# Memory keys and values, the w_glu unit and the new token's scores computed inside the attention heads; memory probabilities turned by a matmul with a scaled identity

**Profiler page.** The page is one execution under the profiler, slowest core; times in us unless marked ns, Lnnn a source line. Parts: engine busy times, 40 slices in busy tenths (PEclk is TensorE's granted clock), DMA queues, the critical chain, the costliest instruction groups (busy, mean ns, idle before and its releaser), DMA issues. The chain is left out here.

```text
span 988.8 us, 14385 instructions; the slowest of 8 cores (969.1 to 988.8 us)
## 1 busy us (share of the span) xinstructions
PE 902.6 (91%) x5446; PEld 693.1 (70%) x5446; DVE 585.9 (59%) x961; ACT 305.7 (31%) x612; POOL 143.2 (14%) x214
## 2 busy tenths in 40 slices
PE   6989999999998999999988979999999996856897
PEld 6869888798887988888766757666566663335684
DVE  6555275573745647367787735677778853775323
ACT  6442251412314123142242210444444353041200
POOL 1136400000000000000001000221233340033000
PEclk9998999999999999999989989999999997755787
DMA  8435143351432724438174876598589315820211
GB/s 228 171 99 130 55 138 80 99 139 67 129 77 88 140 70 132 70 113 180 33 182 142 84 196 158 116 211 178 127 197 204 87 33 157 253 67 1 64 43 64
DMA packets 113613, 118.75 MB, mean 120 GB/s; under 512 B 66814, under 2 KB 82792, under 8 KB 112010
## 3 DMA queue, kind: packets, MB, share of 16 engines
q1 hardware_dynamic: 109498, 110.38, 45.3%
q10 hardware_dynamic: 2736, 4.29, 1.6%
q0 software_dynamic: 1312, 3.18, 1.4%
HBM read 84.00 MB, written 33.81 MB: 119 GB/s over the span
## 5 line engine op out<-in xcount | busy, mean ns | idle before, releaser
L1275 PE MATMUL banks<-x_hi,w_hi 128*128 128x512 f32 x488 | 196.9, 403 | 7.1 <-DVE x_lo L914 4.7
L1275 PE MATMUL banks<-x_lo,w_hi 128*128 128x512 f32 x488 | 194.4, 398 | 0.0
L1275 PE MATMUL banks<-x_hi,w_lo 128*128 128x512 f32 x488 | 194.2, 398 | 0.0
L1275 PE MATMUL banks<-w_hi,x_hi 128*128 128x390 f32 x256 | 97.5, 381 | 24.3 <-DVE x_lo L914 22.3
L1695 ACT ACTIVATE probs<-banks,negc 128x512 f32<-128x512 f32 (+7 forms) x192 | 86.4, 480 | 100.2 <-PE banks L1765 91.2
L1275 PEld LDWEIGHTS banks<-x_hi,w_hi 128*128 128x128 f32 x488 | 93.0, 191 | 30.8 <-issue 6.3
L1275 PEld LDWEIGHTS banks<-x_hi,w_lo 128*128 128x128 f32 x488 | 92.9, 190 | 22.1
L1275 PEld LDWEIGHTS banks<-x_lo,w_hi 128*128 128x128 f32 x488 | 92.9, 190 | 20.7 <-issue 0.2
L1617 DVE TENSOR_REDUCE part_max<-banks 128x1 f32<-128x512 f32 x120 | 79.9, 685 | 34.0 <-PE banks L1732 16.8
L1275 PE MATMUL banks<-w_hi,x_lo 128*128 128x390 f32 x256 | 90.9, 355 | 0.0
L1275 PE MATMUL banks<-w_lo,x_hi 128*128 128x390 f32 x256 | 90.9, 355 | 0.0
(11 more groups left out here) (372 smaller groups left out, 1422.6 us busy)
## 6 DMA issues: line engine op xcount, KB each, us to landing
x_raw<-in_x_t SPq DMA_DIRECT2D x72, 256.0 KB, 5.2
w_lo_raw<-in_w_in SPq DMA_DIRECT2D x4, 1536.0 KB, 9.8
out_v_all<-v_stage SPq DMA_DIRECT2D x32, 192.0 KB, 3.5
u_ft<-u_stage SPq DMA_DIRECT2D x24, 256.0 KB, 2.0
u_chunks<-u_ft SPq DMA_DIRECT2D x64, 96.0 KB, 4.1
k_one<-khi_t SPq DMA_DIRECT2D x24, 256.0 KB, 5.5
k_hi_lo<-khi_t SPq DMA_DIRECT2D x12, 512.0 KB, 12.5
k_hi_lo<-klo_t SPq DMA_DIRECT2D x12, 512.0 KB, 14.7
```

The lines of the kernel that those rows point to most:

```text
L1275: mm = pe.matmul(dst, lhsT, rhs, start=(k == 0 and ws is whi and xs is xhi), stop=(k == KD - 1 and ws is wlo))
```

**Timings so far.**

| what | value |
|---|---|
| median of 3 runs | 1001.06 us (996.73 to 1003.75) |
| the profiled execution's own time | 990.67 us |
| its span, slowest core | 988.8 us (cores: 969.1 to 988.8) |
| TensorE busy (matmul) | 902.6 us, 91% |
| VectorE, ScalarE, GpSimd busy | 585.9, 305.7, 143.2 us |
| last VectorE step of the last head | 823.37 us from the span's start |
| second part | 827 to 918.6 us |
| third part | 918.8 us to the end |
| TensorE busy in the second part: unit; its new-token columns; turns of the memory; sums of log f; projection; turn of the keys | 9.76; 2.38; 3.15; 1.1; 18.50; 1.12 us |

**Task.**

```python
z = einsum('bld,de->ble', rmsnorm(x, g_norm), w_in)    # q, k, v, f, gates, u, q_m
def fox_attend(q, c_q, q_pos, k, v, c_k):              # prompt, and new token on cached pages
    s = einsum('bqhd,bkhd->bhqk', q, k) * HEAD_DIM ** -0.5 + c_q - c_k
    p = softmax(where(causal, s, -inf), axis=-1)
    return einsum('bhqk,bkhd->bqhd', p, v)
def memory_kv(mem, g_mem, w_mem_kv):
    kv = einsum('bnd,de->bne', rmsnorm(mem, g_mem), w_mem_kv)
    return split(kv, 2, axis=-1)
def memory_attend(q, k, v):
    p = softmax(einsum('bqhd,bnhd->bhqn', q, k) * HEAD_DIM ** -0.5, axis=-1)
    return einsum('bhqn,bnhd->bqhd', p, v)
def out_projection(...):
    a = fox_out * silu(gate_a)
    s = gelu(ssm_y)
    s = s * sigmoid(einsum('blc,ce->ble', s, w_glu) + b_glu) * silu(gate_s)
    m = mem_out * silu(gate_m)
    return x + einsum('ble,ed->bld', concatenate([a, s, m], axis=-1), w_out)   # then rmsnorm by g_final
```

**Patch.**

- The memory tokens and `w_mem_kv` are loaded during the heads. Their squares (ScalarE, head 1), turn and the first projection (head 2), second projection and turn of the keys (head 3) run between the tiles of the heads; ScalarE takes the products out of bank 5.
- The nine wide matmuls of `w_glu` and the new token's columns run in the last head (heads count from 0 to 5); the Gelu before them moves to the end of the projection, the sigmoids behind the last head's exponentials. The gating multiplies run in the tiles of the memory attention.
- The new token's loads are issued after the scores of head 4; its products with the cached keys, its scores and row maxima run on VectorE in the last head, the maximum over partitions on GpSimd behind its last sum. The cache's pages are gathered in heads 2 to 5 in another order.
- In the second part no normalized probabilities are written: VectorE writes an identity times 1/sum (128 columns in place of 256), and the turn of the probabilities is a matmul with it. The load of `w_out` is the first thing that this part issues.

```diff
+                    if b == NTB and i == 11:
+                        act.wait_ge(s5.y_out, 3 * NTB)
+                        act.wait_ge(s5.s_out, 2)
+                        fx.gelus(act)
...
+    UNIT_TILES = (12, 15, 18)
+    PAGES_TILE, LOG_F_TILE, SCORE_TILES = 13, 21, (14, 16, 18, 20)
+    PAGES_FREE = 5
...
+        return c.bank[5 if h + 1 < NF else 0]
...
+            if h == 0:
+                mem.load(sp, a)
+            if h == 3:
+                mem.store(sp, o)
+            if h == 4:
+                sp.wait_ge(sc, NT * (h + 1))
+                mem.load_new(nc, sp, a, o)
...
+                if h == mem.TURN_HEAD and kb == POOL_TILES[0]:
+                    mem.scale(pool)
+                if h == mem.LAST_HEAD + 1 and kb == POOL_TILES[0]:
+                    pool.wait_ge(mem.copies, mem.KEYS_AT)
...
+        new.largest(pool)
...
+                if h == NF - 1 and kb == PAGES_TILE:
+                    new.later_pages(dve)
+                if h == NF - 1 and kb in SCORE_TILES:
+                    new.multiply(dve, SCORE_TILES.index(kb))
+                if h == NF - 1 and kb - 1 in SCORE_TILES:
+                    new.reduce(dve, SCORE_TILES.index(kb - 1))
+                if h == NF - 1 and kb == SCORE_TILES[-1] + 2:
+                    new.new_scores(dve)
+                if h == NF - 1 and kb == SCORE_TILES[-1] + 4:
+                    new.maxima(dve)
...
+                if h == mem.SQ_HEAD and kb in mem.SQ_TILES:
+                    mem.square(act, mem.SQ_TILES.index(kb))
+                if h == mem.TURN_HEAD and kb in mem.COPY_TILES:
+                    mem.copy_turned(act, mem.COPY_TILES.index(kb))
+                if h == mem.TURN_HEAD and kb == mem.FIRST_COPY:
+                    mem.take(act, 0)
+                if h == mem.LAST_HEAD and kb == mem.SECOND_COPY:
+                    mem.take(act, 1)
+                if h == mem.LAST_HEAD and kb == mem.KEYS_COPY:
+                    mem.take_keys(act)
...
-        mx.gelus(act)
-
-    fx.scalar = scalar
+        mx.unit_gates(act, c, mem.sig)
...
+        if h == mem.TURN_HEAD + 1:
+            pe.wait_ge(mem.copies, mem.XT_AT + 1)
+        if h == mem.LAST_HEAD + 1:
+            pe.wait_ge(mem.copies, mem.KEYS_AT)
...
+                    if h == mem.TURN_HEAD and kb in mem.TURN_TILES:
+                        if kb == mem.TURN_TILES[0]:
+                            pe.wait_ge(o_norm, h)
+                        mem.turn(pe, mem.TURN_TILES.index(kb))
+                    if h == mem.TURN_HEAD and kb in mem.FIRST_TILES:
+                        i = mem.FIRST_TILES.index(kb)
+                        mem.project(pe, 0, 2 * i, 2 * i + 2)
+                    if h == mem.LAST_HEAD and kb in mem.SECOND_TILES:
+                        i = mem.SECOND_TILES.index(kb)
+                        if i == 0:
+                            pe.wait_ge(o_norm, h)
+                        mem.project(pe, 1, 2 * i, 2 * i + 2)
+                    if h == mem.LAST_HEAD and kb == mem.KEYS_TILE:
+                        mem.turn_keys(pe)
+                    if h == NF - 1 and kb in UNIT_TILES:
+                        i = UNIT_TILES.index(kb)
+                        if i == mx.NKS - 1:
+                            pe.wait_ge(o_norm, h)
+                        mx.unit(pe, c, i)
+                    if h == NF - 1 and kb == UNIT_TILES[-1] + 1:
+                        mx.new_unit(pe, c)
+                    if h == NF - 1 and kb == LOG_F_TILE:
+                        new.later_log_f(pe)
...
+class Memory:
+    SQUARES, TURNS = 4, KD // 2
+    SQ_HEAD, TURN_HEAD, LAST_HEAD = 1, 2, 3
+    SQ_TILES = (20, 22, 24, 26)
+    TURN_TILES, COPY_TILES = (13, 15, 17, 19), (14, 16, 18, 20)
+    FIRST_TILES, FIRST_COPY = range(21, 25), 26
+    SECOND_TILES, SECOND_COPY, KEYS_TILE, KEYS_COPY = range(13, 17), 19, 21, 23
+    XT_AT, KV_AT, KEYS_AT = SQUARES + KD, SQUARES + KD + MT, SQUARES + KD + MT + 1
...
+    def load(self, sp, a):
+        sp.dma_start(self.x[:], a["mem_prompt"].rearrange("o (t p) d -> p (o t) d", p=P)).then_inc(self.in_, 16)
+        sp.dma_start(self.w[:], a["w_mem_kv"].rearrange("o (k p) n -> p (o k) n", p=P)).then_inc(self.in_, 16)
+    def load_new(self, nc, sp, a, o):
+        c, z = self.c, self.c.zs[0]
+        for j in range(2):
+            sp.wait_ge(c.z_stored[j], 16 * NSEG // 2)
+            sp.wait_ge(c.o_stored[j], 16 * (OWN_TILES // 2))
+        sp.dma_start(self.q[:], c.qm_t.rearrange("(a p) t -> p a t", p=P)).then_inc(self.new_in, 16)
+        with nc.allow_non_contiguous_dma(reason="one token"):
+            for dst, c0, w in ((self.qb, CQ, WF), (self.kb, CK, WF), (self.mq, CQM, WM)):
+                sp.dma_start(dst[:], z[c0:c0 + w].partition_broadcast(P)).then_inc(self.new_in, 16)
...
+        sp.dma_start(self.mk[:], a["cache_mem_k"].rearrange("(t p) w -> p t w", p=P)).then_inc(self.new_in, 16)
+        sp.dma_start(self.mv[:], a["cache_mem_v"].rearrange("(t p) w -> p t w", p=P)).then_inc(self.new_in, 16)
+        sp.dma_start(self.gate[:], c.gate_t[WF + WS:D].rearrange("(a p) t -> p a t", p=P)).then_inc(self.new_in, 16)
...
+    def square(self, act, n):
+        t, half = divmod(n, 2)
+        act.wait_ge(self.in_, 32)
+        act.activation(self.kv[:, n % 2], self.x[:, t, D // 2 * half:D // 2 * (half + 1)], ACT.Square,
+                       accum_out=self.square_sums[:, n:n + 1]).then_inc(self.copies, 1)
...
+    def turn(self, pe, j):
...
+        for i in range(2):
+            for t in range(self.MT):
+                k = 2 * j + i
+                tr = pe.transpose(self.c.bank[5][:, (2 * i + t) * P:(2 * i + t + 1) * P], self.x[:, t, k * P:(k + 1) * P], self.c.ident[:])
+        tr.then_inc(self.products, 1)
+    def copy_turned(self, act, j):
+        act.wait_ge(self.products, j + 1)
+        for i in range(2):
+            k = 2 * j + i
+            act.activation(self.x[:, :, k * P:(k + 1) * P], self.c.bank[5][:, 2 * i * P:2 * (i + 1) * P].rearrange("p (t q) -> p t q", q=P),
+                           ACT.Copy, scale=self.gm[:, k:k + 1]).then_inc(self.copies, 1)
+    def project(self, pe, t, k0, k1):
+        if k0 == 0:
+            pe.wait_ge(self.copies, self.XT_AT)
+        for k in range(k0, k1):
+            mm = pe.matmul(self.c.bank[5][:], self.x[:, t, k * P:(k + 1) * P], self.w[:, k, :], start=(k == 0), stop=(k == KD - 1))
+        if k1 == KD:
+            mm.then_inc(self.products, 1)
+    def take(self, act, t):
+        act.wait_ge(self.products, self.TURNS + t + 1)
+        act.wait_ge(self.scaled, 3)
+        act.activation(self.kv[:, t, :], self.c.bank[5][:], ACT.Copy, scale=self.rstd[:, t:t + 1]).then_inc(self.copies, 1)
+    def turn_keys(self, pe):
+        pe.wait_ge(self.copies, self.KV_AT)
+        for b in range(2):
+            for t in range(self.MT):
+                tr = pe.transpose(self.c.bank[5][:, b * NMEM + t * P:b * NMEM + (t + 1) * P], self.kv[:, t, b * P:(b + 1) * P], self.c.ident[:])
+        tr.then_inc(self.products, 1)
+    def take_keys(self, act):
+        act.wait_ge(self.products, self.TURNS + self.MT + 1)
+        act.activation(self.kt[:].rearrange("p a n -> p (a n)"), self.c.bank[5][:], ACT.Copy).then_inc(self.copies, 1)
...
+    def later_pages(self, dve):
+        done, lfx, lf = self.chain(dve), self.lfx, self.past.lf
+        dve.wait_ge(self.past.got, 16 * 2 * NPG)
+        done(dve.memset(lfx[:, NPG - 1, :], 0.0))
+        for g in range(NPG - 2, -1, -1):
+            done(dve.tensor_tensor(lfx[:, g, :], lfx[:, g + 1, :], lf[:, g + 1, :], A_))
...
+    def later_log_f(self, pe):
+        pe.wait_ge(self.step, self.LFX_AT)
+        bf = self.c.bank[6][:, self.BF:self.BF + NPG * NF]
+        pe.matmul(bf, self.c.lower_strict[:], self.past.lf[:].rearrange("p g h -> p (g h)"), start=True, stop=False)
+        pe.matmul(bf, self.c.ones[:], self.lfx[:].rearrange("p g h -> p (g h)"), start=False, stop=True).then_inc(self.pe_step, 1)
+    def multiply(self, dve, j):
+        done, g = self.chain(dve), slice(NPG // self.PIECES * j, NPG // self.PIECES * (j + 1))
+        if j == 0:
+            dve.wait_ge(self.mem.new_in, self.mem.NEW_IN)
+        done(dve.tensor_tensor(self.prod[:, g], self.past.k[:, g], self.mem.qb[:].unsqueeze(1).to_broadcast([P, NPG // self.PIECES, WF]), M_))
+    def reduce(self, dve, j):
+        done, g = self.chain(dve), slice(NPG // self.PIECES * j, NPG // self.PIECES * (j + 1))
+        done(dve.tensor_reduce(self.sc[:, g], self.prod[:, g].rearrange("p g (h d) -> p g h d", d=HD), AX.X, A_))
+    def new_scores(self, dve):
+        done, mem = self.chain(dve), self.mem
+        done(dve.tensor_tensor(self.nprod[:], mem.qb[:], mem.kb[:], M_))
+        done(dve.tensor_reduce(self.new[:], self.nprod[:].rearrange("p (h d) -> p h d", d=HD), AX.X, A_))
+        done(dve.tensor_scalar(self.new[:], self.new[:], HD ** -0.5, None, M_))
+        done(dve.tensor_tensor(self.mprod[:], mem.mk[:], mem.mq[:].unsqueeze(1).to_broadcast([P, 2, WM]), M_))
```

(140 more changed lines are left out.)

219 lines of the change are left out of this document (96 added, 123 removed).

**Forecast.** The prediction took TensorE to bound the heads and the second part to be a chain with TensorE half idle. 1001 - 31 (second part) + 24 (moved matmuls) + 2 (VectorE's wait) = 996 us, range 982 to 1009.

**Outcome.** Run time went up by 1.1%.

The changed kernel took 999.29 us as the median of 21 runs (992.02 to 1027.88), the kernel before 998.87 us (984.08 to 1056.98) beside it. In some executions of either kernel the cores of one die show a lower clock and the time is longer, and with these left out the ratio is 1.0106, with a 95% interval of 1.0082 to 1.0130. The change is slower by 1.1%, where 996 us, half a per cent faster, had been forecast. The profiled execution of the changed kernel took 998.48 us with a span of 996.8 us on core 2 (cores: 981.5 to 996.8).

A forecast was written before the change was run, and what follows sets the result against it.

The forecast's parts named there:

- the second part: Between last head and third part: early weights and work moved out shorten this chain by about 31 us.
- the moved matmuls: In the heads: TensorE's moved pieces add 27 us at full clock, less 3 us swallowed by gaps, so 24 us.
- VectorE's wait in the last head: Last head: the new token's loads may hold VectorE's first product, adding 2 us.
- the third part: After the second part: it stays as it is, no change in time.
- The case against: Late new-token loads cost TensorE 6 us, middle heads lose 5, weights land no sooner than 850: 1012 us; slower had chance 0.18.
- ScalarE's and bank 5's extra waits: Middle heads, within the case against: these waits cost 5 us.
- Scaling an identity in place of the probabilities: Second part: the narrower scaling saves little, as four scalings took 4.93 us, mostly waiting for GpSimd's split.

**Why the prediction was wrong.**

The forecast was a sum: the second part shorter by 31 us, the heads longer by 24 for the moved matmuls and by 2 for VectorE's wait in the last head, the third part as before; 996 us. Measured was a ratio of 1.0106 (1.0082 to 1.0130).

**The main cause: TensorE stops in head 1, and loses its clock by it.** The squares of the memory tokens, in ScalarE's stream at tile 20 of head 1, wait for both memory loads. These are issued at 673.0 and 673.6 us on the slowest core; the weights landed 14.2 us later; ScalarE arrived at 678.8, stood 9.0 us and held up the exponentials behind it. TensorE idled 8.1 us and then worked 28 us without a gap at a granted clock of 0.50 (the lower of its two levels, 1.2 GHz), before it was back at 0.98 over the rest of head 2 and at 1.00 in head 3. Half of those 28 us is 14, with the stop 22 us, on that core. Three measurements show it. The loads and the wait alone, put into the kernel before, lengthened its heads by 21.1 us (157.1 to 178.2) and the kernel by 1.4% (0.4 to 2.4%). With the squares waiting for the tokens alone, the ratio fell from 1.0106 to 1.001. And with no stop left in head 1, by later squares and the weights issued behind the first keys of head 3, heads 1 and 2 took 77.6 us in place of 99.3, and the kernel 0.983 (0.970 to 0.996) of the one before: the same work in the same heads, and the change is a gain. As medians of the cores, that is 23.4 us of the 46.8 that the heads had grown by. What is left, 23.4 in the heads against 29.0 saved between them and the third part, is 5.6 us less, where the forecast had 5 less. The rest of the gain lies in the third part, which the change doesn't touch (below).

The Trainium skill's page "TensorE: Matmul & The Clock Gate", section "Loop structure matters more than you think", shows a wait for a DMA that idles TensorE and leaves it to run at half rate afterwards. This trace agrees: 0.50 from 689 to 717 us, behind the stop that ended at 688.8.

**The step that failed** is the one that took the added waits as free. The forecast priced the matmuls put between the tiles, and never asked when the new loads of head 1 land against the tile that waits for them, though a semaphore that counts both loads, and the tile, stood in the change. The case against named "ScalarE's and bank 5's extra waits" at 5 us for all middle heads, and only as something that could go wrong. On the slowest core they cost 8.1 us of standing, and the clock of the 28 us behind, 22 in all. A stop was priced by its own length, in a stage where TensorE has nothing to catch up with.

**The moved matmuls: right.** They were put at 27 us at full clock, less 3 for gaps. Without the stop the heads were 23.4 us longer than before (180.5 against 157.1): head 2 +9.2, head 3 +6.2, head 5 +9.6. Leaving out 12 of the 16 matmuls of the memory projection gave 10.1 us back in heads 2 and 3, between cores at full clock. In heads that keep TensorE busy, moved work costs what it takes.

**The second part: right.** From the last head's end to the third part it was 101.1 us before and 71.9 after, 29.2 less for a forecast of 31. The weights do gate it: they were said to start ScalarE's slices 18 us after the barrier, and it was 16.1. Scaling an identity in place of the probabilities had been put at little, and saved next to nothing: four scalings took 4.54 us beside GpSimd's split, 4.93 before.

**VectorE's wait in the last head: there, but free.** The new token's first product waited 2.7 us on the slowest core for the last of the new loads, and up to 5.5 us on another, where the forecast put 2 us on the kernel. On both, head 5 took 30.5 us, 9.6 more than the median before. On the slowest core TensorE was busy 30.41 of them, where it had been busy 20.16 us: the moved matmuls fill the head, and the wait adds nothing. The case against, which made this wait its main point at 6 us, had the wrong load. The one core whose last head took 35.1 us lost the 4.6 by its clock, which fell to 0.50 with TensorE busy 35.28 of the 35.40 us before.

**The third part: not as before.** It took 59.7 us in place of 65.6, as medians of the cores. In the kernel before four cores had a granted clock of 0.76 to 0.78 there and took 68.7 to 70.0 us, the others 0.95 to 0.98 and 60.9 to 62.4; after the change all had 0.96 or 0.97. The kernel before with only the load and the wait added had 0.95 to 0.98 too, with the third part's code and the second part's untouched, so the higher clock doesn't need what was moved. The 5.9 us are luck, which no term of the forecast stood for: without them the stages of the changed kernel add up to 17.6 us more than before, not 11.7. The kernel without the stop has them too. What holds the clock down on some cores there was not settled; each kernel was seen in one profiled execution.

**What to carry to other kernels.**

Before work is hidden between the tiles of a busy stage, put three times side by side for each new wait: when its load is issued, what is ahead of it on its queue, and when the tile that waits is reached. An engine that runs in order passes a wait on to everything behind it, and where TensorE is the bound, price each stop of it with the clock that it loses behind the stop: here 14 us for a stop of 8 on the slowest core, 4 for one of 10 on another. Let each consumer wait for the data that it reads alone, and put loads that nobody needs soon behind those that TensorE needs next.

**What the runs showed of the hardware.**

Stops of TensorE in a stage that otherwise keeps it busy were followed by a low clock, mostly for far longer than the stop. After 8.1 us of idling it worked 28.00 of 28.00 us at 0.50, after 3.95 us 26.00 of 26.00 us at 0.50, and after 2.90 us 14.00 of 14.00 us at 0.52. The length of the stop does not set what follows: after 9.97 us on one core it was 8.38 us of work at 0.50, after 1.43 us on another 23.90. A core whose longest stop there was 1.0 us had 0.95 over the head and showed no such stretch behind it, and without any stop over 1 us head 1 had 0.95 to 1.00 on all eight cores. The kernel before shows the same on one core: a stop of 1.23 us for the keys of a later head, then 16.60 of 16.60 us at 0.50. What sets how long the clock stays low is open, and it also fell once in the last head with no stop ahead of it.

A queue's load can stop TensorE through another load: with 3 MB issued just ahead of them, the first keys of head 3 came late on seven of eight cores, by 1.9 to 3.4 us; with 2 MB of the 3 issued behind them, on none. The Trainium skill's page "DMA: Bandwidth & Descriptors", section "Queues, rings and completion order", says that each DMA engine takes the descriptors of a ring in their order; these runs agree with it, by the waits just told.
